# One sum moved by a step, and a head's turnings put together, in a hybrid attention layer

## What was changed

The third sum moves from step 4 to step 5 and is formed in the second probability buffer; head 1, the first to use that buffer, waits for it, and the high parts of step 5's values wait for the second sum only. All turnings of a head stand in one place: behind the last piece of a step in the full units, behind the fifth in steps with two fills of scores, at the end in steps without scores. In quad and hex units the value products of the head before are put directly in front of them.

```diff
--- before.py
+++ after.py
@@ -125,7 +125,7 @@
     return OP_OF[("r", q, 0)] - AHEAD
 
 
-FOLD_SLOTS = [2, 3, 4, 10]
+FOLD_SLOTS = [2, 3, 5, 10]
 FOLD_COUNT = [0, 3, 5, 8, 10]
 FOLD_STORES = [6, 7, 8, 9]
 EARLY_AT = [0, 1, 2, 2]
@@ -669,6 +669,8 @@
 
         def fold_full(n):
 
+            if n == 2:
+                return probs[:, 1, 0:1024].rearrange("p (k c) -> p k c", k=4)
             return fold_two[:, :, :] if n % 2 else fold_one[:, :, :]
 
         def product_out(q, p):
@@ -1347,14 +1349,21 @@
                 if s in TURNS:
                     h = HEADS[TURNS[s]]
                     turn = [lambda h=h, f=f: turns(h, f) for f in range(h.tfills)]
-                between = score[:2]
                 misc = [lambda m=m, at=at: turn_misc(m, at) for m, (slot, at) in enumerate(MISC) if slot == s]
                 value = [lambda: values(HEADS[VALUES[s]])] if s in VALUES else []
 
-                between += misc + value if score else [lambda: None] * 3 * len(value) + value + misc
-                between += score[2:] + turn
-                if score:
+                whole = s in VALUES and HEADS[VALUES[s]].kind in (QUAD, HEX)
+                single = [lambda group=(value if whole else []) + turn: [f() for f in group]]
+                split = [] if whole else value
+                if len(score) > 2:
+                    between = score[:2] + misc + split + score[2:]
+                    between += [lambda: None] * (KT_D - 1 - len(between)) + single
+                elif score:
+                    between = score + misc + split
+                    between += [lambda: None] * (4 - len(between)) + single
                     between += [lambda: None] * (KT_D - len(between))
+                else:
+                    between = [lambda: None] * 3 + split + misc + single
                 pieces = step_pieces(s)
                 n, m = len(pieces), len(between)
                 for i, piece in enumerate(pieces):
@@ -1637,7 +1646,7 @@
                             if u:
                                 act.wait_ge(valued, HU * (u - 1))
                             elif j:
-                                act.wait_ge(folded_lo, 3)
+                                act.wait_ge(folded_lo, 2)
                             nc.scalar.copy(split_values(u)[:, 2 * j:2 * j + 2, :, 0, :],
                                            src.rearrange("p (t h c) -> p t h c", t=2, h=HU)).then_inc(v_split_hi, 1)
                         else:
@@ -2004,6 +2013,8 @@
                 if h.n >= 2 and f == 0:
                     last = HEADS[h.n - 2]
                     dve.wait_ge(turned, last.t0 + last.tfills)
+                if h.n == 1 and f == 0:
+                    dve.wait_ge(folded_lo, 3)
                 at = pfill(h.kind, f)
                 dst = probs[:, h.n % 2, at + lo:at + hi]
                 if h.kind in RESIDUE:
@@ -2164,7 +2175,7 @@
 
                 hi = [h_quarter(hT_hi, i, j).bitcast(F32) for i in range(2) for j in range(2)]
                 lo = [h_quarter(hT_lo, i, j).bitcast(F32) for i in range(2) for j in range(2)]
-                out, other = fold_full(n), fold_full(n + 1)
+                out = fold_full(n)
 
                 def add(a, b, op, count):
 
@@ -2178,7 +2189,7 @@
                     add(out, lo[2], ALU.add, 2)
                     add(out, lo[3], ALU.add, 3)
                 elif n == 1:
-                    add(other, hi[0], ALU.subtract, 1)
+                    add(fold_full(0), hi[0], ALU.subtract, 1)
                     add(out, lo[0], ALU.subtract, 2)
                 elif n == 2:
                     dve.wait_ge(folded_lo, 1)
```

## What the kernel has to compute

```python
def hybrid_layer(x, norm_g, w_in, b_merge, w_pa, w_pb, w_out):
    h = rmsnorm(x, norm_g)                                    # x: 1 x 512 x 1024
    proj = jnp.einsum('bsd,dc->bsc', h, w_in)
    a_qkv, z_a, b_qkv, z_b, r_a, r_b = jnp.split(proj, offs, axis=-1)
    # three groups of 4 heads, (window, dilation) = (128,1), (512,4), (2048,16)
    for g, (window, dilation) in enumerate(DIL_CONFIGS):
        o, lse = dilated_band_attention(a_qkv[:, :, g, 0], a_qkv[:, :, g, 1], a_qkv[:, :, g, 2],
                                        window, dilation, slopes_a[g])
    ...
    y_a = jnp.einsum('bsc,cd->bsd', attn_a * jax.nn.silu(z_a), w_pa)
    # 8 heads; with 512 positions and blocks of 256 this is full causal attention
    attn_b = moba_attention(b_qkv[:, :, 0], b_qkv[:, :, 1], b_qkv[:, :, 2], alibi_slopes(MOBA_HEADS))
    y_b = jnp.einsum('bsc,cd->bsd', attn_b * jax.nn.silu(z_b), w_pb)
    merged = jax.nn.sigmoid(r_a + b_merge[:D_MODEL]) * y_a + jax.nn.sigmoid(r_b + b_merge[D_MODEL:]) * y_b
    return x + jnp.einsum('bsd,de->bse', merged, w_out)
# and a final rmsnorm
```

## Baseline

| what | value |
|---|---|
| median of 3 runs | 431.94 us (431.89 to 432.98) |
| profiled execution | 432.12 us, span 430.3 us |
| PE (TensorE products) busy | 418.2 us, 97% |
| DVE (VectorE) busy | 302.6 us, 70% |
| ACT (ScalarE) busy | 232.4 us, 54% |
| turnings, L1294 | 140 products, 272 ns each |
| residue value products, L1335 | 64 products, 268 ns each |

### Its profile

The page is one execution under the profiler, slowest core; times in us unless marked ns, Lnnn a source line. Parts: engine busy times, 40 slices in busy tenths (PEclk is TensorE's granted clock), DMA queues, the critical chain, the costliest instruction groups (busy, mean ns, idle before and its releaser), DMA issues.

```text
span 430.3 us, 7121 instructions
## 1 busy us (share of the span) xinstructions
PE 418.2 (97%) x2526; PEld 371.9 (86%) x2526; DVE 302.6 (70%) x520; ACT 232.4 (54%) x487; POOL 219.7 (51%) x158
## 2 busy tenths in 40 slices
PE   6899899999999999999999999999999999999994
PEld 6789898899889988998888888888999999988884
DVE  3879836477756766757956674596687768589956
ACT  5745465566664764556756564454444545532634
POOL 5854323233547543574459655343435433734790
PEclk9999999999999999999999999999999999999999
DMA  8783534936999769321531326540443134199905
GB/s 286 245 246 104 191 84 149 297 109 221 333 282 380 296 214 303 99 99 49 149 98 50 100 91 240 195 135 2 134 136 95 54 122 136 38 388 401 425 7 197
DMA packets 49187, 77.23 MB, mean 179 GB/s; under 512 B 4440, under 2 KB 39296, under 8 KB 47616
## 3 DMA queue, kind: packets, MB, share of 16 engines
q1 hardware_dynamic: 44256, 67.91, 47.7%
q10 hardware_dynamic: 4896, 8.86, 5.6%
HBM read 55.73 MB, written 14.74 MB: 164 GB/s over the span
## 4 chain that ended last, share of the span: by engine, by line
PE 88%; DVE 7%; ACT 2%; issue 1%; DMA 1%; DVEq 0%; ACTq 0%
PE ps L1181 14%; PE ps L1182 14%; PE ps L1185 14%; PE ps L1399 5%; PE ps L1398 5%; PE ps L1397 5%; PE ps L1222 4%; PE ps L1294 4%; PE ps L1223 3%; PE ps L1224 3%; PE ps L1275 3%; DVE fold_one L2171 3%; PE ps L1445 3%; PE ps L1444 3%; PE ps L1446 3%; PE ps L1313 2%
## 5 line engine op out<-in xcount | busy, mean ns | idle before, releaser
L991 POOL TENSOR_TENSOR w_lo<-raw,w_hi 128x1024 fp32r<-128x1024 f32 x39 | 95.9, 2459 | 105.9 <-ACT w_hi L1498 105.8
L1181 PE MATMUL ps<-hT_hi,w_hi 128*128 128x512 f32 x240 | 97.3, 405 | 1.1 <-DVE hT_lo L1904 1.1
L1185 PE MATMUL ps<-hT_lo,w_hi 128*128 128x512 f32 x240 | 93.9, 391 | 0.0
L1182 PE MATMUL ps<-hT_hi,w_lo 128*128 128x512 f32 x240 | 93.8, 391 | 0.0
L1073 POOL TENSOR_TENSOR w_lo<-raw,w_hi 128x512 fp32r<-128x512 f32 (+1 forms) x34 | 42.4, 1266 | 49.5 <-ACT w_hi L1520 49.5
L1185 PEld LDWEIGHTS ps<-hT_lo,w_hi 128*128 128x128 f32 x240 | 45.1, 188 | 9.8
L1181 PEld LDWEIGHTS ps<-hT_hi,w_hi 128*128 128x128 f32 x240 | 45.2, 188 | 7.6 <-issue 1.3
L1182 PEld LDWEIGHTS ps<-hT_hi,w_lo 128*128 128x128 f32 x240 | 45.3, 189 | 6.2
L1222 PE MATMUL ps<-w_hi,hT_hi 128*128 128x256 f32 x160 | 45.6, 285 | 1.7 <-DVE V_split_even L1931 1.7
L1224 PE MATMUL ps<-w_lo,hT_hi 128*128 128x256 f32 x160 | 44.7, 279 | 0.0
L1223 PE MATMUL ps<-w_hi,hT_lo 128*128 128x256 f32 x160 | 44.7, 279 | 0.0
(11 more groups left out here) (275 smaller groups left out, 1051.3 us busy)
## 6 DMA issues: line engine op xcount, KB each, us to landing
raw<-in_w_in SPq DMA_DIRECT2D x25, 1024.0 KB, 5.9
KTs<-KTs SPq DMA_DIRECT2D x20, 256.0 KB, 4.4
folds<-folded_early SPq DMA_DIRECT2D x4, 1024.0 KB, 8.8
wq_raw<-in_w_out SPq DMA_DIRECT2D x4, 1024.0 KB, 9.8
folded<-folds SPq DMA_DIRECT2D x4, 1024.0 KB, 5.9
t_three<-output_weight_sums SPq DMA_DIRECT2D x2, 2048.0 KB, 11.5
output_weight_sums<-ws_parts ACTq DMA_DIRECT2D x6, 512.0 KB, 6.3
raw<-in_w_out SPq DMA_DIRECT2D x3, 1024.0 KB, 4.9
```

The costliest lines, as they stand in the source:

```text
L991: nc.gpsimd.tensor_tensor(ring(w_lo, n, kt), src, ring(w_hi, n, kt).bitcast(F32), ALU.subtract).then_inc(lo_ready, 1)
L1181: pe.matmul(out, wh, hh, start=(k == 0), stop=False)
L1182: pe.matmul(out, wl, hh, start=False, stop=False)
L1185: return pe.matmul(out, wh, hl, start=False, stop=(k == kts - 1))
```

## On the chip

The edit saved 0.55% of the run time.

The changed kernel takes 429.78 us (median of 4 runs, 429.56 to 430.30) against 432.46 us for the kernel before on the same chips: ratio on record 0.9945 (the two medians alone would give 0.9938), interval 0.9933 to 0.9957, so 1.9 to 2.9 us less. The span of the profiled execution falls from 430.3 to 428.1 us; PE is busy for 417.7 us of it.

What follows compares the result with a forecast made beforehand. The prediction took TensorE, busy for 97% of the span, to set the time. From 431.94 us it took 1.8 us for the moved sum and 0.1 us for merged groups: about 430.0 us, range 429.1 to 430.9.

Steps and rivals of the forecast that it cites:

- 1.8 us for the sum: Ahead of step 6: forming the third sum in step 5 removes TensorE's 1.66 us idle time and one product's pace.
- Nothing new waits behind it: After the moved sum: step 5's low parts follow by 49.6, before step 7 needs their bank; all 1.8 us on the path.
- A group of turnings has no price: Returns from turnings to products on TensorE: 0.11 us per turning, 0.23 us product distance, nothing more per group.
- 0.1 us for all groups merged: Grouping of turnings on TensorE: the gain allowed for all merged groups together, 0.1 us.
- The risk that was named: Full heads: copies get too little time before value products; 0.5 us at eight heads gives back 4 us, 434 us; thought unlikely.

## Review

### Why the prediction was right

The main cause is the place of the third sum in VectorE's order. Before, VectorE formed it (42.16 to 48.04 us, about 5.9 us) directly ahead of the subtraction that frees the bank of step 4, so TensorE stood idle for 1.66 us ahead of step 6. With the sum one step later the subtraction is done by 43.2 us, the idle time is gone, and step 5 takes 5.60 us instead of 7.42. Moving the sum alone took 1.86 us out of the projection's steps, of 2.40 us for the whole change. Forming the sum in the other buffer without moving it gave nothing: 432.27 us against 432.02, with the same 1.66 us of idle time.

That the time, 429.78 us, lies only 0.2 us from the forecast 430.0 is in part luck. The forecast started from 431.94 us, and beside the changed kernel the kernel before took 432.46; the gain in the steps was 2.40 us where 1.9 was forecast.

- **The size, 1.8 us for the sum: right.** The prediction took the idle time and the distance of one product; step 5 gave back 1.82 us. The idle time alone would have been too little: it is counted from the recorded end of the product before (46.97 + 0.28 us), while the next product would have started 0.12 us behind that one's start; from start to start the stop took 1.94 us.
- **Nothing new waits behind it: right.** The moved sum ends at 48.90 and step 5's low parts at 49.62, as forecast (49.6); step 7 needs them at 53.87. The lead arrives at the end: from the first product behind the 40 steps to the last of all it is 131.36 us before and 131.35 after.
- **A group of turnings has no price: right, and the appearance against it was strong.** The first product behind turnings is recorded at 0.48 us instead of 0.39, and that times the 24 groups saved (18 of turnings, 6 of value products) would be about 2 us. But starts tell otherwise: ten turnings in one group took 1.09 us, in groups of four, four and two 0.44 + 0.44 + 0.22. Cutting the full heads' turnings into five groups each, 32 groups more, cost 0.14 us in all by the trace. The Trainium skill, Perfetto Trace Analysis, section "Tensor Engine Instruction (MATMUL, LD_WEIGHTS)", says that the profiler estimates a matmul's end instead of observing it. This case agrees: 0.48 us are recorded where starts show no loss.
- **0.1 us for all groups merged: the term that was mis-sized.** Grouping alone gave 0.47 us, in the times (431.55 against 432.02) and in the steps (278.50 against 278.97). Two parts of it weren't seen.

  First, the price was read from turnings only; a group of residue value products does have one. The timeline of PE before, and after:

```profile
125.06 1.00 PE L1335 MATMUL ps<-V_odd,probsT 128*128 128x64 f32 x8
125.87 0.48 PE L1181 MATMUL ps<-hT_hi,w_hi 128*128 128x512 f32 x1
126.18 0.39 PE L1182 MATMUL ps<-hT_hi,w_lo 128*128 128x512 f32 x1
126.41 0.39 PE L1185 MATMUL ps<-hT_lo,w_hi 128*128 128x512 f32 x1
126.64 0.60 PE L1294 MATMUL ps<-ident,probs 128*128 128x128 f32 x4
127.00 0.48 PE L1181 MATMUL ps<-hT_hi,w_hi 128*128 128x512 f32 x1
127.31 0.39 PE L1182 MATMUL ps<-hT_hi,w_lo 128*128 128x512 f32 x1
```

```profile
124.14 1.00 PE L1337 MATMUL ps<-V_odd,probsT 128*128 128x64 f32 x8
124.98 0.61 PE L1296 MATMUL ps<-ident,probs 128*128 128x128 f32 x4
125.34 0.47 PE L1183 MATMUL ps<-hT_hi,w_hi 128*128 128x512 f32 x1
125.65 0.39 PE L1184 MATMUL ps<-hT_hi,w_lo 128*128 128x512 f32 x1
```

  Before, its eight products (from one start to the second product behind, less 0.23) took 0.89 us and the four turnings behind the next piece 0.44, together 1.33; put together they take 1.28. Six steps gain 0.04 to 0.06 us each by this and two lose 0.02, which makes the 0.28 us of steps 14 to 23.

  Second, the new list of what stands between the pieces puts the value products of step 29, and a single turning of coefficients behind them, one piece earlier, which nobody would call grouping. That removes a small wait of TensorE in step 30. The timeline of PE before, at the third scores, then that of DVE before, and after:

```profile
224.86 0.62 PE L1275 MATMUL ps<-KTs,QTs 128*128 128x384 f32 x2 [0.17 <-DVE probs L2023]
```

```profile
222.16 0.28 DVE L1944 COPY gdif<-ps 16x128 f32<-16x128 f32 x1 [4.10 <-PE ps L1246]
222.47 0.68 DVE L2059 TENSOR_TENSOR o_full<-ps,o_lows 64x512 f32<-64x512 f32 x1
223.08 1.40 DVE L1917 SCALAR_TENSOR_TENSOR QTs<-ps,QTs 64x512 fp32r<-64x512 f32 x2
224.51 0.62 DVE L2023 SCALAR_TENSOR_TENSOR probs<-d_full,ps 128x128 f32<-128x128 f32 x2
```

```profile
219.58 0.28 DVE L1953 COPY gdif<-ps 16x128 f32<-16x128 f32 x1 [3.17 <-PE ps L1248]
219.89 0.68 DVE L2070 TENSOR_TENSOR o_full<-ps,o_lows 64x512 f32<-64x512 f32 x1
220.90 1.41 DVE L1926 SCALAR_TENSOR_TENSOR QTs<-ps,QTs 64x512 fp32r<-64x512 f32 x2 [0.32 <-ACT QTs L1641]
222.34 0.62 DVE L2034 SCALAR_TENSOR_TENSOR probs<-d_full,ps 128x128 f32<-128x128 f32 x2
```

  Before, VectorE waited for that single turning (L1246, the last product ahead of step 30) to copy it, then took the value products (o_full), and only then the low parts of step 29's queries and the mask that the third scores of step 30 need. The mask began 2.63 us behind the start of step 30. After, the copy and the value products are done while ScalarE still writes the queries' high parts (VectorE waits 0.32 us for these), and the mask begins 2.27 us behind that start. ScalarE isn't the cause: it turns to the queries 0.17 us behind the start of step 30 before and 0.20 after. The product ahead of those scores was followed at a distance of 0.57 us before (224.29 to 224.86) and of 0.27 us after; the kernels with the old order of PE show the wait, those with the new order don't. So this is the main cause in small: VectorE's own order, with a late turning ahead of work that was ready. It is read from the six traces; no run moved the turning alone.
- **A small loss that wasn't foreseen.** Step 11 takes 6.70 us instead of 6.52 in every kernel with the new groups and 6.51 or 6.52 in every one without. Its value products moved away from its end, and step 12 starts 0.16 us late. In the changed kernel the low parts of a weight tile were ready at 91.19 us and step 12 started at 91.44, and in the other two kernels with the new groups it starts 0.25 to 0.26 us behind them as well; that step 12 waited for these is a reading of the traces, not tried.
- **The risk that was named, turnings at the end of a step that hold up the full heads' next value products (4 us given back): it didn't come.** The twelve steps of the full units take 97.05 us instead of 97.46.

The parts add up in the 40 steps: 1.86 us with the sum alone and 0.47 us with the groups alone make 2.33 us, against 2.40 us with both.

The Trainium skill, Perfetto Trace Analysis, the same section, also says that VectorE's execution queue is strictly first in, first out. The trace of the kernel before agrees with what follows from it: ScalarE had written the high parts of step 4's values by 42.28, yet the subtraction began only at 48.07, when the sum ahead of it was done.

### What to carry to other kernels

Where an engine that is busy for 70% makes the busiest one wait, look at what stands ahead of the releasing instruction in its own order; long work with a late deadline belongs behind short work that frees a bank. Price an interleaving by distances of starts, not by the durations of matmuls: what looked like 0.09 us for each group of turnings was some 4 ns. And reordering a list moves everything in it; compare the length of every step before and after, since small gains and losses of that kind (here 0.3 and 0.2 us) don't show in the total.

### What the runs showed of the hardware

Plain float32 turnings of 128 x 128 follow each other at 0.11 us, though each is recorded at 0.27 us, and they stand among split products without a price that could be seen (0.14 us for 32 more groups by one trace of each kernel, some 4 ns each). A group of eight float32 value products with 64 columns each does cost about 0.05 us when it stands alone instead of directly in front of turnings; why these two differ was not tried.
